# The norm's sums of squares spread over more steps of a feed-forward block, its root two steps later

## The diff under test

In blocks two to four the sums of the last square tiles no longer follow each other behind step 2 of tile 0; one square tile's four sums follow each of several steps. In block three the sums of the two norms are taken apart too. The `root` entry moves behind step 2 of tile 1 and the `spread` entry behind step 5 of tile 1, in all four blocks; VectorE's reciprocal moves with them from step 6 to step 7 of tile 0. The order of the products stays.

```diff
@@ -140,12 +140,15 @@
 def ffn_steps():
 
 
-    steps = [("p", 0, 1), ("p", 0, 5), ("p", 0, 2), ("root", 0, 0), ("p", 0, 6)]
+    steps = [("p", 0, 1), ("p", 0, 5), ("p", 0, 2), ("p", 0, 6)]
     for n in range(1, FT):
-        steps += [("p", n, 1), ("p", n, 2), ("p", n - 1, 7)]
+        steps += [("p", n, 1), ("p", n, 2)]
+        if n == 1:
+            steps.append(("root", 0, 0))
+        steps += [("p", n - 1, 7), ("p", n, 5)]
         if n == 1:
             steps.append(("spread", 0, 0))
-        steps += [("p", n, 5), ("p", n - 1, 3), ("p", n, 6), ("p", n - 1, 4)]
+        steps += [("p", n - 1, 3), ("p", n, 6), ("p", n - 1, 4)]
         if n in BEFORE_DOWN:
             steps += [("down", BEFORE_DOWN[n], m) for m in range(DT)]
     last = FT - 1
@@ -774,7 +777,7 @@
 
             s = FFN[f][5]
             for k in range(1, DT):
-                for x, t in ((1, 4), (0, 3)) if f == 2 else ((0, s),):
+                for x, t in (((0, 3), (1, 4)) if k == 6 else ((1, 4), (0, 3))) if f == 2 else ((0, s),):
                     if k in ADDED_BY_POOL[f]:
                         end = ("acc", acc_after(t, k))
                     elif k == DT - 1:
@@ -1217,14 +1220,14 @@
                     q.wait_ge("acc", done - 2 if k > 1 else 0)
                     e.tensor_tensor(dst[:, NM:L], dst[:, NM:L], TMP[:, slot, NM:L], ALU.add).then_inc(S["acc"], 1)
 
-        def pe_square_sums(e, q, f, src, k, opens=False):
+        def pe_square_sums(e, q, f, src, k, opens=False, norms=(4, 3)):
 
 
             s = FFN[f][5]
             pair, free = pair_of["root", s]
             if opens:
                 q.wait_ge(*free[1])
-            for t in ((4, 3) if f == 2 else (s,)):
+            for t in (norms if f == 2 else (s,)):
                 R = FFN[f][0] if f != 2 or src is None and t == 4 else REAL
                 at = PS[:, 2 * pair + 1, HALF:HALF + 5] if t != 3 else PS[:, 2 * pair + 1, HALF + 7:HALF + 12]
                 if src is None:
@@ -1255,17 +1258,30 @@
                 elif f != 2:
                     q.wait_ge("acc", ACC_BASE[FFN[f][5]] + 3)
                     pe_square_sums(e, q, f, None, 0, opens=True)
-            if step == ("p", 0, 5):
-                if f == 2:
+            if f == 0 and step == ("p", 0, 5):
+                pe_square_sums(e, q, f, TMP, 3)
+                pe_square_sums(e, q, f, TMP, 4)
+            if f == 0 and step == ("p", 0, 2):
+                for k in range(5, DT):
+                    pe_square_sums(e, q, f, TMP, k)
+            if f in (1, 3):
+                for k, at in ((4, ("p", 0, 5)), (5, ("p", 0, 2)), (6, ("p", 0, 6)), (7, ("p", 1, 1))):
+                    if step == at:
+                        pe_square_sums(e, q, f, TMP, k)
+            if f == 2:
+                if step == ("p", 0, 5):
                     q.wait_ge("acc", acc_after(4, 3))
                     q.wait_ge("meta_acc", 1)
-                    pe_square_sums(e, q, f, None, 0)
-                if f == 0:
-                    pe_square_sums(e, q, f, TMP, 3)
-                pe_square_sums(e, q, f, TMP, 6 if f == 2 else 4)
-            if step == ("p", 0, 2):
-                for k in range(7 if f == 2 else 5, DT):
-                    pe_square_sums(e, q, f, TMP, k)
+                    pe_square_sums(e, q, f, None, 0, norms=(3,))
+                    pe_square_sums(e, q, f, TMP, 6, norms=(3,))
+                if step == ("p", 0, 2):
+                    pe_square_sums(e, q, f, TMP, 6, norms=(4,))
+                if step == ("p", 0, 6):
+                    pe_square_sums(e, q, f, None, 0, norms=(4,))
+                if step == ("p", 1, 1):
+                    pe_square_sums(e, q, f, TMP, 7, norms=(4,))
+                if step == ("p", 1, 2):
+                    pe_square_sums(e, q, f, TMP, 7, norms=(3,))
 
         def dve_folded_sums(e, q):
             q.wait_ge("rsum", 5)
@@ -1566,6 +1582,10 @@
                     if x >= 2 and x % 2 == 0:
                         dve_low_hidden(e, q, f, x - 1)
                     freed = freed_by(f, step)
+                    if x == 0 and f == 2:
+                        dve_two_roots(e, q)
+                    elif x == 0:
+                        dve_root(e, q, s, R)
                     for i in freed:
                         dve_split(e, q, i)
                     t = half_of(du_tile(x, 1), R, 1)
@@ -1588,10 +1608,6 @@
                 if kind == "p" and y == 6:
                     if x == 0:
                         dve_late_operands(e, q, f, 2)
-                        if f == 2:
-                            dve_two_roots(e, q)
-                        else:
-                            dve_root(e, q, s, R)
                     for i in freed_by(f, step):
                         dve_split(e, q, i)
                 if kind == "p" and y == 4:
```

## What the kernel has to compute

```
def rms_norm(x, g):
    xf = x.astype(jnp.float32)
    y = xf * lax.rsqrt(jnp.mean(xf * xf, axis=-1, keepdims=True) + RMS_EPS)
    return (y * g.astype(jnp.float32)).astype(x.dtype)

def swiglu(h, w_gate, w_up, w_down):
    return (jax.nn.silu(h @ w_gate) * (h @ w_up)) @ w_down
...
        n = rms_norm(h, ffn1_norm[l])
        h = h + 0.5 * swiglu(n, ffn1_w_gate[l], ffn1_w_up[l], ffn1_w_down[l])
...
        n = rms_norm(h, ffn2_norm[l])
        h = h + 0.5 * swiglu(n, ffn2_w_gate[l], ffn2_w_up[l], ffn2_w_down[l])
```

## The kernel as it stood

| | |
|---|---|
| median of 3 runs | 2469.55 us (2465.84 to 2470.41) |
| profiled execution | 2469.12 us, span 2467.2 us |
| TensorE (PE) busy | 2427.5 us, 98% of the span |
| VectorE (DVE) busy | 1707.5 us, 69% |
| ScalarE (ACT) busy | 1080.0 us, 44% |
| chain that ended last | TensorE 88%, VectorE 6%, ScalarE 3% |
| mean granted clock of TensorE | 0.988 |

### One profiled run, no edit

The page is one execution under the profiler, slowest core; times in us unless marked ns, Lnnn a source line. Parts: engine busy times, 40 slices in busy tenths (PEclk is TensorE's granted clock), DMA queues, the critical chain, the costliest instruction groups (busy, mean ns, idle before and its releaser), DMA issues.

```text
span 2467.2 us, 48942 instructions
## 1 busy us (share of the span) xinstructions
PE 2427.5 (98%) x20393; PEld 2234.9 (91%) x20393; DVE 1707.5 (69%) x2951; ACT 1080.0 (44%) x1980; POOL 98.8 (4%) x108
## 2 busy tenths in 40 slices
PE   9999999999999999999999999999999999999998
PEld 7999999996887989898999999899778888989896
DVE  6878675646556879688879585243986445879694
ACT  5544343334434535255535254112884234535252
POOL 0000001000320000001000002000000000000001
PEclk8999999999999899999999999999999999999999
DMA  3333232220001233332232332223122333233322
GB/s 138 96 108 103 93 104 89 78 80 19 4 4 52 98 100 105 102 99 72 97 111 95 100 104 90 88 81 92 53 59 77 98 94 103 95 103 103 103 93 71
DMA packets 72378, 213.00 MB, mean 86 GB/s; under 512 B 12796, under 2 KB 20028, under 8 KB 72032
## 3 DMA queue, kind: packets, MB, share of 16 engines
q1 hardware_dynamic: 70496, 209.03, 26.7%
q0 software_dynamic: 480, 0.73, 0.2%
q10 hardware_dynamic: 1184, 0.12, 0.0%
HBM read 207.61 MB, written 2.20 MB: 85 GB/s over the span
## 4 chain that ended last, share of the span: by engine, by line
PE 88%; DVE 6%; ACT 3%; issue 2%; DMA 0%; DVEq 0%; ACTq 0%
PE PS L866 21%; PE PS L1401 20%; PE PS L1358 11%; PE PS L1360 11%; PE PS L1359 11%; DVE WL L951 2%; PE PS L1236 1%; ACT WH L939 1%; PE PS L2873 1%; PE PS L2259 1%; PE PS L1709 1%; PE PS L1708 1%; PE PS L1710 1%; PE PS L2209 1%; PE PS L2849 1%
## 5 line engine op out<-in xcount | busy, mean ns | idle before, releaser
L1358 PE MATMUL PS<-OPH,WH 128*128 128x256 f32 (+1 forms) x2112 | 606.7, 287 | 3.2 <-DVE OPL L1108 2.8
L1360 PE MATMUL PS<-OPH,WL 128*128 128x256 f32 (+1 forms) x2112 | 602.8, 285 | 0.0
L1359 PE MATMUL PS<-OPL,WH 128*128 128x256 f32 (+1 forms) x2112 | 601.0, 285 | 0.0
L939 ACT ACTIVATE WH<-WR 128x1024 fp32r<-128x1024 f32 (+2 forms) x277 | 275.5, 995 | 563.5 <-PE PS L866 272.6
L951 DVE TENSOR_TENSOR WL<-WR,WH 128x1024 fp32r<-128x1024 f32 (+2 forms) x277 | 318.7, 1151 | 190.0 <-ACT WH L939 190.0
L1358 PEld LDWEIGHTS PS<-OPH,WH 128*128 128x128 f32 x2112 | 404.0, 191 | 7.8 <-DVE OPL L1108 3.0
L1359 PEld LDWEIGHTS PS<-OPL,WH 128*128 128x128 f32 x2112 | 404.0, 191 | 1.6 <-issue 1.3
L1360 PEld LDWEIGHTS PS<-OPH,WL 128*128 128x128 f32 x2112 | 403.1, 191 | 0.0
L939 ACT ACTIVATE WH<-SUMS 128x512 fp32r<-128x512 f32 x352 | 211.1, 623 | 230.0 <-DVE SUMS L977 186.8
L951 DVE TENSOR_TENSOR WL<-SUMS,WH 128x512 fp32r<-128x512 f32 x352 | 234.8, 687 | 21.6 <-ACT WH L939 21.2
L866 PE MATMUL PS<-NHI,WH 128*128 128x264 f32 (+2 forms) x960 | 234.7, 310 | 1.0 <-ACT TMP L2652 1.0
(11 more groups left out here) (481 smaller groups left out, 4636.1 us busy)
## 6 DMA issues: line engine op xcount, KB each, us to landing
WR<-in_ffn_up SPq DMA_DIRECT2D x64, 512.0 KB, 3.9
WR<-in_ffn_down SPq DMA_DIRECT2D x64, 512.0 KB, 3.7
WR<-in_ffn_gate SPq DMA_DIRECT2D x56, 512.0 KB, 3.8
WR_MORE<-in_ffn_gate SPq DMA_DIRECT2D x32, 512.0 KB, 4.5
WR_MORE<-in_ffn_up SPq DMA_DIRECT2D x24, 512.0 KB, 4.0
WR<-in_ffn_down SPq DMA_DIRECT2D x32, 384.0 KB, 3.2
WR<-in_w_gate SPq DMA_DIRECT2D x24, 512.0 KB, 3.6
WR<-in_w_out SPq DMA_DIRECT2D x16, 512.0 KB, 3.6
```

Of the source, the lines that this page charges most:

```text
L939: e.activation(split_unit(i)[0][:, 0:w], src, ACT.Copy).then_inc(S["w_hi"], 1)
L1358: e.matmul(o, wh[:, at:at + 128], hi, start=k == 0 and s in (1, 2, 5), stop=False, skip_group_check=True)
L1359: e.matmul(o, wh[:, at:at + 128], lo, start=False, stop=False, skip_group_check=True)
L1360: last = e.matmul(o, wl[:, at:at + 128], hi, start=False, stop=k == 3, skip_group_check=True)
```

## A guess before measuring

TensorE, busy nearly without a gap, was taken to set the end. From 2469.55 us, minus 1.7 (block four) and 6.85 (block three), plus 1.5 (block two), came about 2462.5 us, range 2457 to 2473.

## Measured

Change in run time: +0.64%.

The changed kernel takes 2484.06 us, the median of 4 runs (2482.70 to 2485.61), against 2469.47 us before (median of 4): 1.0064 of it, 95% interval 1.0052 to 1.0076. It is 14.6 us slower. The profiled execution took 2485.61 us, its span is 2483.7 us.

The account below looks back on a forecast made before the run.

Parts of the forecast that it names:

- dealt out they would still cost that: Block four, last tiles: twelve sums of squares, 24 passes, take 2.73 us at full clock and cost the same when dealt out.
- work, waits and clock: TensorE, busy nearly without a gap: only its work, its waits and its granted clock can move the time.
- The clock, which was to be won back: Without long runs of sums, block four keeps full clock, gaining 1.7 us; block three gets back 6.85, half of 13.7 us.
- the forecast had put 1.5: Block two: clock still falls behind its untouched wait, and scattered sums may hold it at half longer, 1.5 us lost.
- The later root: Root and spread, needed only when the first hidden tile is scaled: moving them should cost nothing and gain nothing.
- The rival: Block three: eight sums pull the clock down, scattered sums prolong it 7 us, costing 3.4; near 2473 us; slower by over 0.2%: 0.15.

## Afterwards

### Why the prediction was wrong

**The main cause.** In blocks two and four the sums of squares behind step 2 of tile 0 had filled a wait. The product that follows them, step 6, adds into the PSUM bank from which ScalarE first has to copy the result of step 1, and ScalarE does that copy behind operands that it makes from VectorE's results. In block four before the change the copy ended at 2111.84 us and step 6 started at 2111.88, right behind the sums: in that place they were free. With the sums dealt out, TensorE waits there for 4.06, 2.99 and 1.75 us in blocks two to four, 8.8 us together, and the same sums run later, when they delay everything. With the sums dealt out as in the change and nothing else altered but that copy, made ahead of ScalarE's other operands, the kernel took 2470.9 us instead of 2484.1, beside 2468.4 for the kernel before. The same earlier copy in the kernel before brought nothing (2467.6 us for 2468.4).

In block three the sums had not all been free: they ran on 3.4 us past the end of the copy. With the change step 6 starts there 11.87 us behind the first sums instead of 15.37, but now it meets the late copy too; the clock falls behind that wait, 26 passes of sums follow at half clock and take 5.5 us, and the block is 4.8 us longer in the end.

**The step that failed: "dealt out they would still cost that".** The prediction took the 2.73 us of the twelve sums in block four as a cost that would stay the same wherever they stood. Of the three things that it said could move the time, work, waits and clock, it left the waits as they were, without asking what step 6 would wait for once the sums were gone, so that only the clock could change. But the sums were no cost where they stood. In block four step 6 starts 7.34 us behind the first sums, before and after alike; everything moved behind it was added to the block. With half of those sums left out of the kernel before, step 6 still started after 7.33 us and the time was 0.9994 of the original. In a timeline with TensorE busy without a gap this cannot be seen on TensorE; it stood on ScalarE, whose copy ended 0.04 us before step 6 started, and the prediction looked only at TensorE's timeline.

**The clock, which was to be won back.** It was forecast that block four would keep its full clock and block three too, for 1.7 and 6.85 us. Both lost it right behind the new wait: block four, at full clock up to 2124 us, has 0.57 and 0.58 in the next two windows of 4 us, after 1.75 us of idleness; block three is at 0.50 for the 16 us from 1176 us, after 2.99 us of idleness. The Trainium skill, page "TensorE: Matmul & The Clock Gate", section "Part 1: The HAM clock gate", says that "the default state is throttled, and activity releases the throttle"; the traces agree in blocks three and four of the changed kernel, where the clock fell behind idleness, and where the earlier copy closes the gap, with 1.00 for 14 us in block three. Idleness is not what preceded the fall in block four before the change: TensorE was recorded as busy throughout, and its clock was 0.58 over the next 4 us.

**The sum.** The missing clock (one minus the granted clock, times the length of the window) is 4 x (0.42 + 0.50 + 0.50 + 0.29) = 6.8 us in block two, 6.85 in block three and 1.7 in block four before, 15.4 together. After, it is 8.5, 8.6 and 3.4 us, 20.5. About 0.9 us of the first and 2.0 us of the second fell into waits in which the clock does not matter, so working time lost to the clock rose by 4.0 us, 0.6 of it in block two, where the forecast had put 1.5. With 8.8 us of waits that makes 12.8 us. With the starts of the same matmuls compared in the two traces, the three blocks are 4.6, 4.8 and 3.5 us longer, 12.9 together. The other 3.6 us of the profiled execution's 16.5 lie outside, 3.0 of them ahead of block two: the first mixer loses them in a stretch at half clock near 580 us that the trace before has not. The kernel that leaves out half of the sums and does not move the root has such a stretch too (0.65 from 576 to 580 us), so it is not shown that the change brings it.

**What was right, and what it was worth.** That dealt-out sums let the clock hold was right as a mechanism in blocks three and four: with the copy out of the way it stayed at 1.00 through their sums, from 1163 to 1177 us and from 2109 to 2120 us. The forecast priced that at 8.5 us, half of the stretches at half clock. It was worth nothing that could be measured: that kernel took 2470.9 us, and the one with the later root alone 2472.2 and 2472.0 us. TensorE reached the spread of the root sooner and waited there 2.6 us in block three and 1.9 us in block four, for VectorE's reciprocal, which stands behind splits of weights in VectorE's order. VectorE was busy for 12.27 of 14 us in block three. Behind these two waits the clock fell again, to 0.57 from 1181 to 1185 us and to 0.65 from 2124 to 2128 us. Compared in the same way with the kernel before, blocks two and three were 0.7 and 1.5 us shorter and block four was 1.9 us longer. So the second step that failed was to turn clock into time without asking which engine comes next.

**The later root.** It was said to cost and gain nothing. Alone it measured 1.0013 and 1.0018 of the kernel before, 3 to 5 us, with three waits for the reciprocal of 2.0 us together and longer mixers. In the one trace of it blocks two to four are together half a microsecond shorter than before, these waits included, and the two mixers 4.0 us longer; whether the later root makes the mixers longer stays open.

**The rival.** The slower end was put at 2473 us, by scattered sums that would hold the clock down. The clock was low for longer, but with the new waits, and the time came out 11 us beyond that end.

### What to carry to other kernels

Before moving work off a busy engine's path, look at what the next instruction there would have waited for: a row that gives way to the next instruction just as another engine releases it (here the copy ended at 2111.84 us and the product behind the sums started at 2111.88) is filler, and moving it opens a gap. First bring the release forward (here one ScalarE copy, ahead of slower operands), then move the filler; here the two together still only came back to 1.0013 of the kernel before. For a stretch at half clock is worth half its length only if no other engine is close behind: in the same window VectorE was busy for 12.27 of 14 us, and the time won on TensorE ended in waits for it.

### What was not expected of the hardware

A gap of only 1.75 us on TensorE, in a stretch already thinned by one-column sums, was followed by 6.8 us at half clock (2124.5 to 2131.4 us). Before the change the clock fell in the same block with no recorded gap at all, at the end of 24 one-column passes that took 2.73 us; here a row that counts as busy did not hold the clock. At half clock a pass of such a sum takes 0.21 us (1.70 us for eight), at full clock 0.114 (2.73 us for 24).
